# One cache pair in a step, and one weight block in a step behind it, in the cross-attention of a decoder layer on eight cores

**Profile.** How to read it: one execution, slowest core, us unless ns; L and a number is a source line. 1 busy time by engine, 2 the same in 40 slices (tenths; PEclk the granted TensorE clock), 3 DMA queues, 4 the chain that set the end, 5 groups by cost and what they waited for, 6 DMA issues and landing times.

```text
span 2304.5 us, 33254 instructions; the slowest of 8 cores (2276.1 to 2304.5 us)
## 1 busy us (share of the span) xinstructions
PE 2147.2 (93%) x13136; PEld 1097.3 (48%) x13136; DVE 849.8 (37%) x1284; ACT 488.5 (21%) x972; POOL 124.9 (5%) x241
## 2 busy tenths in 40 slices
PE   5999999999998999869657999999999999999998
PEld 2445555555554564434323454454544544445443
DVE  3434677752221141324234114324134142340417
ACT  2333456630000052222334200000000000000013
POOL 0001000000000000111110000000000000000000
PEclk8999999999999999989888999999999999999999
DMA  9439957868659827865984652434334344335324
GB/s 235 136 87 120 125 101 180 185 152 193 108 99 169 170 52 130 162 128 120 180 139 93 110 102 49 83 61 74 68 61 74 56 73 74 67 62 94 71 55 164
DMA packets 48773, 257.12 MB, mean 112 GB/s; under 512 B 6000, under 2 KB 8560, under 8 KB 25968
## 3 DMA queue, kind: packets, MB, share of 16 engines
q0 software_dynamic: 32336, 192.99, 48.6%
q1 hardware_dynamic: 16288, 62.03, 8.2%
HBM read 418.99 MB, written 28.98 MB: 194 GB/s over the span
## 4 chain that ended last, share of the span: by engine, by line
PE 86%; DMA 8%; DVE 3%; issue 2%; ACT 1%; DVEq 0%; POOL 0%; SPq 0%; ACTq 0%; POOLq 0%
PE PS L377 42%; PE PS L1183 12%; PE PS L437 5%; PE PS L425 5%; PE PS L789 4%; PE PS L854 4%; PE PS L1154 2%; PE PS L387 2%; DMA RA<-cast 2%; DMA RX<-xs 2%; DMA RA<-cv 1%; DMA RA<-ck 1%; PE PS L410 1%; PE PS L896 1%; PE PS L719 1%
## 5 line engine op out<-in xcount | busy, mean ns | idle before, releaser
L377 PE MATMUL PS<-RH,SL 128*128 128x512 bf16 (+2 forms) x5424 | 908.0, 328 | 2.5 <-DVE RX L1731 2.0
L377 PEld LDWEIGHTS PS<-RH,SL 128*128 128x128 bf16 x5424 | 460.8, 98 | 444.3 <-issue 5.8
L1981 DVE TENSOR_TENSOR RA<-oo,PS 128x512 bf16<-128x512 f32 x128 | 64.6, 558 | 619.6 <-PE PS L377 609.7
L1183 PE MATMUL PS<-SL,RA 128*128 128x512 bf16 x1296 | 282.4, 379 | 1.6 <-DVE RA L1989 1.0
L2042 DVE TENSOR_TENSOR RX<-RX,PS 128x512 f32<-128x512 f32 x360 | 245.9, 687 | 73.8 <-PE PS L1183 53.7
L1546 ACT ACTIVATE oo<-PS 128x512 f32<-128x512 f32 x128 | 54.7, 497 | 881.5 <-PE PS L377 862.9
L1183 PEld LDWEIGHTS PS<-SL,RA 128*128 128x128 bf16 x1296 | 125.9, 98 | 155.4 <-issue 5.5
L425 PE MATMUL PS<-RH,SL 128*128 128x512 bf16 (+2 forms) x816 | 138.7, 325 | 1.1 <-DVE RA L1772 0.6
L789 PE MATMUL PS<-SL,RA 128*128 128x512 bf16 x576 | 127.3, 382 | 6.1 <-DVE RX L1870 6.1
L854 PE MATMUL PS<-RH,SL 128*128 128x512 bf16 (+1 forms) x672 | 117.8, 330 | 2.5 <-DVE RX L1934 1.8
L425 PEld LDWEIGHTS PS<-RH,SL 128*128 128x128 bf16 x816 | 67.6, 97 | 62.9 <-issue 1.4
(11 more groups left out here) (225 smaller groups left out, 1694.1 us busy)
## 6 DMA issues: line engine op xcount, KB each, us to landing
SL<-w_in POOLq DMA_DIRECT2D x24, 1024.0 KB, 12.8
SL<-w_gate POOLq DMA_DIRECT2D x22, 1024.0 KB, 8.1
SL<-w_up POOLq DMA_DIRECT2D x22, 1024.0 KB, 8.1
SL<-w_down POOLq DMA_DIRECT2D x20, 1024.0 KB, 8.2
RA<-cv POOLq DMA_DIRECT2D x32, 512.0 KB, 9.6
RX<-xp SPq DMA_DIRECT2D x13, 1024.0 KB, 7.2
RX<-xprev SPq DMA_DIRECT2D x8, 1024.0 KB, 17.8
cast<-ck POOLq DMA_DIRECT2D x16, 512.0 KB, 54.2
```

What stands on the lines that cost most here:

```text
L377: ins = pe.matmul(psf(k, b0 + i, n), w[:, kc, 128 * c:128 * c + 128], src[:, kc, t0:t0 + n], start=kc == 0, stop=kc == KC - 1)
L1183: ins = pe.matmul(psf(k, down_bank(n)), k.hid[:, g % 2, k_, 128 * t:128 * t + 128], w[:, k_, co:co + 512], start=k_ == 0, stop=k_ == 3)
L1981: dve.tensor_tensor(out=k.hid[:, g % 2, i % 4, t0:t0 + n], in0=k.gsb[:, t0:t0 + n], in1=psf(k, bank, n), op=ALU.mult).then_inc(*S["v_hid"] ...
```

**Old kernel.**

| what | value |
|---|---|
| time, median of 3 runs (lowest to highest) | 2310.36 us (2308.51 to 2312.55) |
| profiled execution: its own time | 2306.2 us |
| its span, slowest core (core 3) | 2304.5 us |
| spans of the eight cores | 2276.1 to 2304.5 us |
| TensorE busy | 2147.2 us (93%) |
| VectorE, ScalarE busy | 849.8 us (37%), 488.5 us (21%) |
| chain of work that ended last | PE 86%, DMA 8%, DVE 3%, issue 2%, ACT 1% |

**Task.**

```python
def memory_xattn_sublayer(x, ln_g, w_xq, w_xo, mk, mv):
    h = rmsnorm(x, ln_g)
    q = (h @ w_xq).reshape(B, T, XA_HEADS, XA_DIM).astype(jnp.float32)
    s = jnp.einsum('bthd,bnhd->bhtn', q, mk.astype(jnp.float32)) * (XA_DIM ** -0.5)
    p = jax.nn.softmax(s, axis=-1)
    o = jnp.einsum('bhtn,bnhd->bthd', p, mv.astype(jnp.float32)).reshape(B, T, D_MODEL)
    return x + o.astype(x.dtype) @ w_xo
# D_MODEL 2048, 4 heads of 512, 256 memory rows for each request
```

**Change tried.** Each group of eight blocks gets five steps, one without a pair and four with one pair each, where before groups had four to seven steps and some steps took two pairs. The output products of head 1 (`outs` with head 1) are all in the last of their steps. The sample's output product of head 1 goes from step 19 to step 21. And the queue issues at most one weight block in a step, behind the step's cache pair, where before it issued all those whose slot was free.

```diff
 STEPS = ([(("xq", 1, u), (), ((0, u),)) for u in range(8)]
-         + [(("xq", 2, u), ((0, 2 * u), (0, 2 * u + 1)) if u < 4 else (), tuple((1, 4 * u - 24 + i) for i in range(4)) if u >= 6 else ()) for u in range(8)]
+         + [(("xq", 2, u), ((0, 2 * u), (0, 2 * u + 1)) if u < 4 else (), tuple((1, i) for i in range(8)) if u == 7 else ()) for u in range(8)]
...
-M_FROM = (0, 6, 10, 14, 18, 23, 30, 35, 40, NSTEP + 4)
+M_FROM = (0, 5, 10, 15, 20, 25, 30, 35, 40, NSTEP + 4)
 CSTEP = [(m, s - M_FROM[m]) for m in range(9) for s in range(M_FROM[m], M_FROM[m + 1])]
...
-SAMPLE_AT = {11: 0, 19: 1, 31: 2}
+SAMPLE_AT = {11: 0, 21: 1, 31: 2}
...
 def pairs_at(m, off):
 
-    if m == 8:
-        return ()
-    return {1: (0,), 2: (1,), 3: (2, 3)}.get(off, ()) if M_FROM[m + 1] - M_FROM[m] == 4 else (off - 1,) if 1 <= off <= 4 else ()
+    return (off - 1,) if m < 8 and off >= 1 else ()
...
-        while done + 2 < len(k.W.blocks) and k.freed[done - NSLOT] <= step:
+        if done + 2 < len(k.W.blocks) and k.freed[done - NSLOT] <= step:
             weights(done, done + 1)
             done += 1
```

**Forecast.** TensorE should set the cross-attention's pace but waits 59.5 us for queued cache blocks. Gains of 14 + 17 + 6 = 37 us and about 2 from the clock make 39, taken as 36: 2274 us, range 2258 to 2296.

**Effect.** Change in run time: -1.4%.

The kernel after takes 2276.77 us (median of four executions, 2275.82 to 2280.31), against 2310.36 us before: the ratio is 0.9857 with a 95% interval of 0.9838 to 0.9876, so 1.4% faster. Now and then an execution falls into a slower state of the chip; the ratios leave those out. There are as many instructions as before, 33254 in both profiles, and as many bytes, 257.12 MB on the DMA engines in both. The profiled span of the slowest core, core 3 in both, falls from 2304.5 to 2274.3 us.

The account below looks back on a forecast made before the run.

Parts of the forecast that it names:

- The main cause: Cross-attention load queue: weight blocks issued in bursts hold up cache pairs; one block between pairs gives 36 us less in all.
- The stall on head 3's fp32 keys: Cross-attention, head 3: TensorE's 19.9 us wait for fp32 keys behind gate and up blocks shrinks to about 3.
- The first stall on keys from the scratch: Cross-attention: TensorE's 17.1 us wait for scratch keys, behind three weight blocks issued in one go, shrinks to about 3.
- waits for values: Cross-attention: two thirds of TensorE's 9.8 us of waits for value blocks go, counted as 6 us.
- The second stall on the scratch: Cross-attention: 12.7 us wait for scratch keys, not counted as gain because transfers bind the stretch.
- a wait of some 8 us for w_xo in step 24: Head 2's output products: later w_xo blocks bring a new wait of some 8 us, replacing the old scratch stall.
- small new ones at the turns between groups: Turns between groups, softmax in one step instead of two: small new waits, lowering the gain from 39 to 36 us.
- The step that failed: Around the cross-attention stalls: TensorE runs below full clock (0.85 and 0.94); shorter stalls give back about 2 us.

**Why the prediction was right, and which of its terms were not.**

It was forecast that the kernel would fall from 2310 to 2274 us, within 2258 to 2296, because weight blocks issued in bursts held up cache pairs in the one load queue; it takes 2276.77 us.

**The main cause holds, and the runs show it.** What makes the kernel faster is that no more than one weight block stands between two cache pairs in the queue. With this one line alone changed in the kernel before, it took 0.9882 of the time of before (0.9865 to 0.9898); with the whole change 0.9857. With the line alone undone in the kernel after, and the pairs left spread over the steps, it took 0.9959: the key stalls came back at 13.0, 6.0 and 20.8 us. The largest piece is one burst: four blocks of gate and up ahead of head 3's last fp32 keys. On core 3 this key pair landed 29 to 31 us after its issue before the change, and 11 to 13 us after. With that burst alone put back in the kernel after, TensorE stood 20.7 us for the keys, and the stretch from head 3's first keys to the FFN took 97.8 us, against 78.2 after and 95.9 before (medians of the cores). The Trainium skill says in DMA: Bandwidth & Descriptors, section "Two DMAs through the same engine are not ordered", that within one queue of one DMA engine descriptors start in order but overlap. The traces fit this: with the burst put back, the key pair issued behind it at 1156 us was first used at 1188.87.

**The stall on head 3's fp32 keys** was put at 19.9 us shrinking to about 3, a gain of 17. It shrank to 1.7, and the stretch from head 3's first keys to the FFN, in which it lies, is 17.5 us shorter on core 3. Right.

**The first stall on keys from the scratch (the bf16 copy in HBM) and the waits for values** were put at 17.1 us shrinking to about 3, and 9.8 us losing two thirds: 20 us in all. The stall itself went to 0.5 us, but w_xq, one of the three blocks that used to stand ahead, is now waited for itself (3.6 us), so the net is nearly what was said. The waits for values went from 9.8 to 5.0 us, a little less than forecast: 4.7 us at head 0 became 1.4, but at head 2 waits of 0.8 and 1.6 us became one of 3.7. The gain at head 0 is the part that the spread of the pairs made: from head 0's to head 1's first keys it takes 74.3 us after and 73.4 with the spread alone, but 79.6 with the queue's order alone and 79.5 before (medians of the cores).

**The second stall on the scratch** was not counted: 12.7 us, to be replaced by a wait of some 8 us for w_xo in step 24, in a stretch bound by its transfers. The wait for w_xo came, at 9.3 us. The runs bear out that the order gains little there: from head 2's to head 3's first keys the kernel takes 73.7 us after and 74.2 with all the bursts put back, although a stall of 6.0 us on the scratch is back and the wait for w_xo is down to 5.9 (medians of the cores; the waits on one). That the transfers set this time fits the DMA share of 0.90, but no run took bytes out of the stretch, so that part is argued. TensorE's timeline after, at that step (start us, us, operation, number, wait in brackets):

```profile
1098.66 3.49 PE L876 MATMUL PS<-SL,MKV 128*128 128x512 bf16 x8 [9.34 <-DMA SL<-w_xo]
...
1107.16 1.87 PE L938 MATMUL PS<-MKV,RA 128*128 128x256 bf16 x8 [4.13 <-ACT RA L1451]
...
1124.73 1.89 PE L876 MATMUL PS<-SL,MKV 128*128 128x512 bf16 x8
```

The block of w_xo went out at 1084.79 us behind another one and two key pairs, and landed 13.6 us later. The second wait, 4.1 us, is one of the small new ones at the turns between groups, for which 3 us were taken off. ScalarE's timeline after shows its source:

```profile
1104.60 0.48 ACT L1472 ACTIVATE RA<-PS,stat 128x256 bf16<-128x256 f32 x1 [1.75 <-DVE stat L1910]
...
1105.96 0.48 ACT L1472 ACTIVATE RA<-PS,stat 128x256 bf16<-128x256 f32 x1
...
1106.41 0.61 ACT L1451 ACTIVATE RA<-PS 128x512 bf16<-128x512 bf16 x1
```

The new grouping puts the exponentials of head 2's cache scores (L1472) right ahead of the copy (L1451) that the prompt's next scores need, in a step with little else for TensorE. Such waits cost 6.5 us in all, against 2.5 before; they are 6.1 us in the run with the spread alone and 2.5 in the run with the order alone, so the spread makes them.

**The step that failed** is a small one: that shorter stalls would give back about 2 us through TensorE's clock. No such gain is seen: its busy time rose by 3.6 us on the slowest core, and over the eight cores the median change is only about half a us less. From head 1's to head 3's first keys, on core 3, 850 matmuls took 129.06 us before and 133.61 after, the largest rise; the eight cores have a median rise of 1.4 us. From head 2's to head 3's first keys the mean granted clock of core 3 is 0.80, between the two levels of 1.2 and 2.4 GHz, where it was 0.89: TensorE stood still there for 9.3, 4.1 and 3.7 us, and right behind the first of these waits eight matmuls of the output product took 3.49 us, where eight of the same take 1.89 some 26 us later (the rows above). Of 13.0 us of idle time that disappeared from head 1's to head 3's first keys, 4.6 went into slower matmuls on that core. The forecast read the lower means around the stalls as time to be won back, but such a mean counts idle time too: in the long stall of before on the fp32 keys (1190 to 1206 us) the clock was 0.50 with no matmul running. That it was the shape of the waits, several short ones where there had been two long ones, is read from the traces and was not tried by itself.

By the forecast's terms the stretch from head 1's to head 3's first keys was to gain about 17 us (14 at the first stall, 3 at the values), less the 3 us taken off for new waits; core 3 gained 8.5 there. Head 0 gave it 5.5 us where about 3 were counted, and head 3 a little more than its 17. So the sum came out near in part by luck: of the 36 us forecast, the two profiled spans show 30.2 and the medians of the times 33.6.

**What to carry to other kernels.**

Where one queue serves both a just-in-time stream and blocks that are needed much later, let at most one of the late ones go out between two of the stream: a slot that is free is no reason to fill it, and here the four gate and up blocks that went out in one go ahead of the keys cost 18 to 20 us. Before spreading the consumers over more steps, change the order alone; here it gave 1.2% of 1.4%, with one line. The Trainium skill says in DMA: Bandwidth & Descriptors, section "SWDGE vs HWDGE vs iDMA", that only GpSimd's transfers convert types. The profile agrees as far as it goes, since GpSimd issues all loads of fp32 weights and caches here. By that rule these loads could not go to another engine's queue while they convert, only be ordered; the bf16 keys from the scratch could, and no run tried it.

**What was not expected of the hardware.**

Shorter waits need not give a better clock: with 13.0 us less idle time between head 1's and head 3's first keys, the mean granted clock of core 3 stayed where it was (0.89 and 0.90) and the same 850 matmuls took 4.6 us longer (1.4 us in the median of the eight cores). With the transfers spaced out, the DMA share from head 3's first keys to the FFN rose from 0.75 to 0.94 and the rate from 131 to 160 GB/s, so the same bytes took 79 us there where they had taken 96.5.
